# Filler rows skipped in the expert gathers and scatters, list and modulation work moved, and a ninth weight buffer for the second layer's experts

**Trace summary.** How to read it: one execution, slowest core, us unless ns; L and a number is a source line. 1 busy time by engine, 2 the same in 40 slices (tenths; PEclk the granted TensorE clock), 3 DMA queues, 4 the chain that set the end, 5 groups by cost and what they waited for, 6 DMA issues and landing times.

```text
span 1210.2 us, 12002 instructions
## 1 busy us (share of the span) xinstructions
PE 1017.3 (84%) x4600; PEld 486.8 (40%) x4600; DVE 382.3 (32%) x841; ACT 270.4 (22%) x488; POOL 167.5 (14%) x161
## 2 busy tenths in 40 slices
PE   5799989999799997887828999997786978877783
PEld 3244436443544343333315546444564433332333
DVE  2189898212441111101114103427215111100113
ACT  3304555316101010000115002224431000000003
POOL 2006890000211111111100000000002111001000
PEclk9799999999699999989968999999896999888896
DMA  9984635817799999999865223001133999999953
GB/s 323 389 307 164 238 121 214 306 69 315 253 341 386 380 384 384 405 391 406 339 228 203 70 69 139 34 37 70 70 139 131 367 392 393 411 395 401 412 251 113
DMA packets 64517, 315.82 MB, mean 261 GB/s; under 512 B 4538, under 2 KB 4883, under 8 KB 52162
## 3 DMA queue, kind: packets, MB, share of 16 engines
q1 hardware_dynamic: 56192, 290.47, 62.6%
q0 software_dynamic: 6752, 20.05, 4.9%
q10 hardware_dynamic: 1506, 4.38, 0.9%
HBM read 301.33 MB, written 13.55 MB: 260 GB/s over the span
## 4 chain that ended last, share of the span: by engine, by line
PE 51%; DMA 24%; issue 7%; POOL 7%; DVE 5%; ACT 4%; SPq 2%; POOLq 0%; PEldq 0%; DVEq 0%; ACTq 0%
DMA ring<-in_moe_w_up 16%; PE ps L768 13%; PE ps L983 7%; POOL V L567 6%; PE ps L979 5%; PE ps L956 5%; DMA H<-in_moe_w_up 4%; PE ps L667 3%; PE ps L784 3%; PE ps L1040 3%; PE ps L680 2%; DVE ps L1683 2%; DMA ring<-in_ada_w 2%; SPq L483 2%; PE ps L697 1%
## 5 line engine op out<-in xcount | busy, mean ns | idle before, releaser
L768 PE MATMUL ps<-ring,UB 128*64 128x512 f32 (+1 forms) x1136 | 273.2, 561 | 51.4 <-DMA ring<-in_moe_w_up 32.4
L768 PEld LDWEIGHTS ps<-ring,UB 128*64 128x64 f32 (+1 forms) x1136 | 92.3, 136 | 177.7 <-issue 168.9
L1564 DVE COPY V<-ps 128x384 f32<-128x384 f32 (+1 forms) x32 | 15.7, 491 | 393.8 <-PE ps L667 393.8
L575 POOL DMA_INDIRECT UB<-token_rows,idx x32 | 29.5, 923 | 711.2 <-DVE idx L1474 309.9
L1683 DVE SCALAR_TENSOR_TENSOR ps<-UB,cw,ps 128x512 f32<-128x512 f32 (+1 forms) x174 | 117.0, 710 | 3.3
L919 PE MATMUL ps<-H,ring 128*128 128x512 f32 x256 | 113.5, 602 | 1.8 <-ACT H L1126 1.8
L1160 ACT ACTIVATE V<-ps 64x512 f32<-64x512 f32 (+1 forms) x46 | 24.1, 525 | 352.9 <-PE ps L768 352.8
L784 PE MATMUL ps<-ring,V 128*64 128x512 f32 (+1 forms) x544 | 97.0, 535 | 2.5 <-issue 2.0
L983 PE MATMUL ps<-H,ring 128*128 128x256 f32 (+1 forms) x256 | 88.7, 500 | 6.4 <-ACT H L1126 5.4
L567 POOL TENSOR_TENSOR V<-V,zrow 128x512 f32<-128x512 f32 x60 | 76.4, 1273 | 100.2 <-ACT zrow L1221 91.7
L768 PE MATMUL ps<-W,UB 128*64 128x512 f32 (+1 forms) x160 | 67.7, 603 | 15.5 <-DMA ring<-in_moe_w_up 14.4
(11 more groups left out here) (229 smaller groups left out, 1071.4 us busy)
## 6 DMA issues: line engine op xcount, KB each, us to landing
ring<-in_moe_w_up SPq DMA_DIRECT2D x25, 2048.0 KB, 24.4
ring<-in_moe_w_down SPq DMA_DIRECT2D x24, 2048.0 KB, 29.6
ring<-in_moe_w_gate SPq DMA_DIRECT2D x24, 2048.0 KB, 28.6
ring<-in_ada_w SPq DMA_DIRECT2D x20, 2048.0 KB, 15.9
ring<-in_conv_pw_w SPq DMA_DIRECT2D x6, 2048.0 KB, 19.1
ring<-in_diff_w_qkv SPq DMA_DIRECT2D x6, 2048.0 KB, 17.1
W<-in_moe_w_gate SPq DMA_DIRECT2D x5, 2048.0 KB, 30.9
W<-in_ada_w SPq DMA_DIRECT2D x4, 2048.0 KB, 7.9
```

Of the source, the lines that this page charges most:

```text
L768: mm = pe.matmul(dst, hT[:, b, k * P:(k + 1) * P][:, half_rows(h)], w[:, k, c * n:(c + 1) * n], start=(k == 0), stop=(k == KC - 1))
```

**Timings so far.**

- median of 3 runs: 1214.58 us (1211.54 to 1218.19)
- profiled execution: 1211.93 us, its span 1210.2 us
- granted TensorE clock, mean: 0.922
- TensorE matmul busy: 1017.3 us (84%)
- VectorE, ScalarE, GpSimd busy: 382.3, 270.4, 167.5 us
- bytes moved by DMA: 315.82 MB, mean 261 GB/s
- shares of the chain that ended last: PE 51%, DMA 24%, issue 7%, POOL 7%, DVE 5%

**Reference program.**

```python
D_MODEL, SEQ, CTX_LEN, DEPTH = 1024, 256, 256, 2
N_EXPERTS, N_GROUPS, TOP_K, D_EXPERT = 16, 4, 2, 512

def _moe(h, router_w, router_b, w_gate, w_up, w_down):
    n_tok = h.shape[0]
    scores = jax.nn.sigmoid((h @ router_w).astype(jnp.float32))
    sel = scores + router_b.astype(jnp.float32)
    group_score = jnp.sum(lax.top_k(sel.reshape(n_tok, N_GROUPS, GROUP_SIZE), TOP_K)[0], axis=-1)
    best_group = jnp.argmax(group_score, axis=-1)
    in_group = (jnp.arange(N_EXPERTS) // GROUP_SIZE)[None, :] == best_group[:, None]
    _, idx = lax.top_k(jnp.where(in_group, sel, -jnp.inf), TOP_K)
    wts = jnp.take_along_axis(scores, idx, axis=-1)
    wts = wts / jnp.sum(wts, axis=-1, keepdims=True)
    gates = jnp.sum(jax.nn.one_hot(idx, N_EXPERTS, dtype=jnp.float32) * wts[..., None], axis=1).astype(h.dtype)
    out = jnp.zeros_like(h)
    for e in range(N_EXPERTS):
        a = jax.nn.silu(h @ w_gate[e]) * (h @ w_up[e])
        out = out + gates[:, e:e + 1] * (a @ w_down[e])
    return out

def reference(...):
    ...
    for i in range(DEPTH):
        m_lat = jnp.split((silu_c @ ada_w[i] + ada_b[i])[:, None, :], ADA_CHUNKS, axis=-1)
        h_lat = _modulate(_rms_norm(lat, norm_mix_g[i]), m_lat[0], m_lat[1])
        ...
        lat = lat + m_lat[2] * y_lat
        h2_lat = _modulate(_rms_norm(lat, norm_ffn_g[i]), m_lat[3], m_lat[4])
        ...
        y = _moe(tokens, router_w, router_b, moe_w_gate[i], moe_w_up[i], moe_w_down[i])
        ...
    return _rms_norm(lat, final_norm_g)
```

**Change tried.** The lists now hold each id less 4096 (`FAR`) for a real row, so that a filler row of the list, whose sum is zero, comes out far beyond the last real id once `FAR` is added back. The gathers and scatters are given a bound and skip rows beyond it; the padding rows of `expert_rows` are gone, and in layer 0 the second half is always issued. The three last adaLN pieces are multiplied ahead of the wait for `pair_r`; the lists of output places are made after expert 0's gate and up products, and the arithmetic on them on VectorE is shorter and later. The wait of load 7 of layer 0 for the first two gathers is gone. Layer 1 gets a ninth slot: half of the tile X (the context half, no longer needed), and three areas of 512 columns in `sg`, `cst` and `yrow`. A piece in it arrives by four transfers, and where it lies in X its 512 columns are read as two products of 256.

```diff
@@ -103,9 +103,9 @@
          + [(ada_key(7), 4), (ada_key(8), 5), (ada_key(9), 6), (("pw2", 0, 0), 2), (("pw2", 0, 1), 3)]
          + [(ada_key(g), slot) for g, slot in zip(range(10, 24), (4, 5, 6, 4, 5, 0, 1, 6, 4, 5, 0, 1, 2, 3))])
 SEQ_B = [(("qkv", 0, n), slot) for n, slot in zip((0, 2, 4, 1, 3, 5), (0, 1, 4, 5, 2, 3))] + [(("wo", 0, 0), 0), (("wo", 0, 1), 1)]
-ORDER = [[6, 4, 5, 0, 7, 1, 2, 3], [4, 5, 2, 3, 6, 0, 1, 7]]
+NINTH = RING + 2
+ORDER = [[6, 4, 5, 0, 7, 1, 2, 3], [4, 5, 2, 3, 6, 0, 1, 7, NINTH]]
 SPARE = [(4, 5, 0), (4, 5, 2)]
-HELD = RING - 1
 
 MIX_BLOCKS = (2, 4)
 LAST = KC - 1
...
     for t in range(NT):
-        c[:, C_TOK + t] = t * P + i
+        c[:, C_TOK + t] = t * P + i - FAR
         for k in range(2):
             to = 2 * (t * P + i) + k
-            c[:, C_DST + k * NT + t] = to
+            c[:, C_DST + k * NT + t] = to - FAR
             at = C_REC + (k * NT + t) * REC
             c[:, at] = t * P + i
             for part in range(2):
...
-            c[:, C_WPAD + h * E + e] = (2 + 2 * h) * (2 * NTOK + (e % 2) * P + h * MH) + i
-        rows = (MH, MQ)[h]
-        c[:, C_WROW + 2 * h] = h * MH + i % rows
-        c[:, C_WROW + 2 * h + 1] = i // rows
+        c[:, C_WROW + h] = (2 + 2 * h) * FAR + i // (MH, MQ)[h]
     return c
 
...
         OF = UB[:, 0:HEADS * SEQ]
         aT = [x.rearrange("p (k t) -> p k t", k=NT) for x in (sg[:, :, :].rearrange("p a b -> p (a b)"), zrow[:, :])]
-        adaR = [zrow[:, 0:512], R[:, :], V[:, 3 * D + FE:4 * D]]
-        picks = [zrow[:, :], UB[:, 3 * D:4 * D], UB[:, 2 * D:3 * D]]
+        adaR = [zrow[:, 0:512], R[:, :], sg[:, 1, :]]
+        picks = [zrow[:, :], zrow[:, :], UB[:, 3 * D:4 * D]]
         tap_tmp = zrow[:, :].rearrange("p (b n) -> p b n", b=2)
         diag = H[:, :, :].rearrange("p j t -> p (j t)")[:, 0:TAPS * P].rearrange("p (k n) -> p k n", k=TAPS)
         HR = H[:, 0:4, :].rearrange("p j t -> p (j t)")
...
         Ls = nc.dram_tensor("slot_records", (2 * NTOK, REC), I32, kind="Internal").ap()
 
-        Ys = nc.dram_tensor("expert_rows", (2 * NTOK + 2 * P + 2, D), F32, kind="Internal").ap()
+        Ys = nc.dram_tensor("expert_rows", (2 * NTOK, D), F32, kind="Internal").ap()
 
...
+            eng.wait_ge(w_in[slot], (64 if slot == NINTH else 16) * (n + 1))
+
+        ninth_parts = [(X[:, :, 0:CTX], 0, CTX), (sg[:, 1:2, :], 4 * FE, FE),
+                       (cst[:, C_COS:C_COS + FE].unsqueeze(1), 5 * FE, FE), (yrow[:, :, FE:2 * FE], 6 * FE, FE)]
+
+        def columns(slot, row, n):
+
+            if slot != NINTH:
+                return [(0, slot_tile(slot)[:, row * FE:row * FE + n])]
+            if row < 4:
+                return [(h * CTX, X[:, 2 * row + h, 0:CTX]) for h in range(2)]
+            return [(0, (sg[:, 1, :], cst[:, C_COS:C_COS + FE], yrow[:, 0, FE:2 * FE], yrow[:, 1, FE:2 * FE])[row - 4])]
 
 
         last_read = {}
@@ -500,10 +502,18 @@
                         sp.wait_ge(m.rows_t, 2 * TL[l])
                     if n < RING + 2 and slot == RING and l == 1:
                         sp.wait_ge(o_p, HEADS)
-                    if l == 0 and n == HELD:
-                        for s in m.h_in:
-                            sp.wait_ge(s, 16)
-                    sp.dma_start(slot_tile(slot), expert_srcs(l, e)[k]).then_inc(w_in[slot], 16)
+                    src = expert_srcs(l, e)[k]
+                    if slot != NINTH:
+                        sp.dma_start(slot_tile(slot), src).then_inc(w_in[slot], 16)
+                        return
+                    if PLACE[key][1] == 0:
+                        chunk_done(sp, n_hr, "mix1", KC - 1)
+                        sp.wait_ge(rot_r, 2 * HEADS)
+                        sp.wait_ge(o_p, HEADS)
+                        sp.wait_ge(m.hs_w, 16 * sum(TL))
+                    for part, at, width in ninth_parts:
+                        rows = part.shape[1]
+                        sp.dma_start(part, src[:, at:at + rows * width].rearrange("p (r n) -> p r n", n=width)).then_inc(w_in[slot], 16)
 
                 for n in range(3 * E):
                     load_piece(n)
@@ -574,7 +584,8 @@
                         pool.wait_ge(m.h_t, 2 * (e - 1))
                     pool.indirect_dma_start(
                         hrow[0:M, e % 2, :], None, Hs[:, :],
-                        bass.IndirectOffsetOnAxis(ap=idx[0:M, e:e + 1].bitcast(U32), axis=0)).then_inc(m.h_in[e % 2], 16)
+                        bass.IndirectOffsetOnAxis(ap=idx[0:M, e:e + 1].bitcast(U32), axis=0),
+                        bounds_check=NTOK - 1, oob_is_err=False).then_inc(m.h_in[e % 2], 16)
 
                 pool.wait_ge(m.idx_r, l + 1)
                 pool.wait_ge(m.hs_w, 16 * sum(TL[0:l + 1]))
...
                 for b in range(2):
                     pool.nop().then_inc(m.y_free, 1)
+                load_rows(2)
+                load_rows(3)
                 pool.wait_ge(m.wrow_r, l + 1)
-                pool.wait_ge(m.num_r, l + 1)
...
-                        pool.indirect_dma_start(Yparts[h], bass.IndirectOffsetOnAxis(ap=wrow[:, e, h:h + 1].bitcast(U32), axis=0),
-                                                y_part(e % 2, h), None).then_inc(m.y_out[e % 2], 16)
 
                     for s in m.y_c:
                         pool.wait_ge(s, e + 2)
-                    half(0)
-                    if NH == 2:
-                        n = pool.value_load(numI[0:1, e:e + 1], min_val=0, max_val=2 * NTOK)
-                        with pool.If(n > MH):
-                            half(1)
-                        with pool.Else():
-
-                            at = 2 * NTOK + 2 * P + e % 2
-                            pool.dma_start(Ys[at:at + 1, 0:QW], zrow[0:1, 0:QW]).then_inc(m.y_out[e % 2], 16)
+                    for h in range(NH):
+                        pool.indirect_dma_start(Yparts[h], bass.IndirectOffsetOnAxis(ap=wrow[:, e, h:h + 1].bitcast(U32), axis=0),
+                                                y_part(e % 2, h), None, bounds_check=2 * NTOK * (2 + 2 * h) - 1,
+                                                oob_is_err=False).then_inc(m.y_out[e % 2], 16)
 
...
                     pool.wait_ge(m.y_out[e % 2], 16 * NH * (e // 2 + 1))
                     pool.nop().then_inc(m.y_free, 1)
 
-                load_rows(2)
-                load_rows(3)
@@ -724,6 +725,9 @@
                             mm = pe.matmul(ps[:, 2, u * E:(u + 1) * E], R[:, c0 + u * P:c0 + (u + 1) * P], C(C_SELE, E),
                                            start=True, stop=True)
                         mm.then_inc(m.route_t, 1)
+                if l == 0:
+                    for g in range(21, 24):
+                        ada_rows(g)
                 pe.wait_ge(m.pair_r, l + 1)
 
                 pe.matmul(ps[:, 2, 2 * T * E:3 * T * E], before, pair[:, 0, 0:T, :], start=True, stop=False)
@@ -734,17 +738,16 @@
                     mm = pe.matmul(ps[:, 2, q * T * E:(q + 1) * T * E], ones, pair[:, q, 0:T, :], start=True, stop=True)
                 mm.then_inc(m.rank_p, 1)
                 pe.wait_ge(m.rows_c, 2 * T)
-                for i in range(1 + NH):
+                def row_list(i):
                     pe.wait_ge(m.pick_r, i + 1)
                     for n in range(2 * T):
                         mm = pe.matmul(list_out(i), pick(l, i)[:, n, :], choices(l, min(i, 1))[:, n, :],
                                        start=(n == 0), stop=(n == 2 * T - 1))
                     mm.then_inc(m.list_p, 1)
+
+                row_list(0)
                 if l == 0:
-                    for g in range(21, 24):
-                        ada_rows(g)
                     ada_turn(2)
-                    pe.wait_ge(ada_c, 3)
 
                 def rows_turned(b, s):
 
...
                             n = FE // len(outs)
-                            for c, dst in enumerate(outs):
-                                mm = pe.matmul(dst, hT[:, b, k * P:(k + 1) * P][:, half_rows(h)], w[:, k, c * n:(c + 1) * n],
-                                               start=(k == 0), stop=(k == KC - 1))
+                            for at, w in columns(slot, k, FE):
+                                for c, dst in enumerate(outs):
+                                    own = w[:, c * n:(c + 1) * n] if n < FE else w
+                                    mm = pe.matmul(dst[:, at:at + own.shape[1]], hT[:, b, k * P:(k + 1) * P][:, half_rows(h)], own,
+                                                   start=(k == 0 and at == 0), stop=(k == KC - 1))
                     return mm
 
                 def act_turned(s):
...
-                            mm = pe.matmul(down_out(h)[c * n:(c + 1) * n, :], eaT[:, k * P:(k + 1) * P][:, half_rows(h)],
-                                           down[:, k, c * w:(c + 1) * w], start=(k == 0), stop=(k == FC - 1))
+                            row, first = divmod(k * D + c * w, FE)
+                            for at, own in columns(down, row, FE):
```

(102 more changed lines are left out.)

**After the run.** The edit hardly moved the run time (-0.46%).

| | median | lowest to highest | runs |
|---|---|---|---|
| before | 1215.28 us | 1209.54 to 1223.04 | 20 |
| after | 1210.36 us | 1202.26 to 1216.01 | 20 |

The ratio is 0.9954, with a 95% interval of 0.9937 to 0.9971: 5.6 us off at 1215.28, between 3.5 and 7.7. The profiled execution (span 1200.6 us) is the fastest of the twenty, so the two profiles differ by more than the medians do. One correction to the text on the kernel before: the wait for the first two gathers stood at `n == HELD`, which is 5: the sixth load of layer 0, not load 7. It is called the hold here.

What follows compares the result with a forecast made beforehand. The prediction took the DMA weight stream to bound both expert stages. Layer 1 skip 10.5, layer 0 skip 4.5 and ninth slot 1.3, less 3 for two lists, made 13.3 us off: 1201 us, between 1191 and 1212.

Steps and rivals of the forecast that it cites:

- The weight stream sets the end of both expert stages.: Both expert stages: DMA engines full from 424 to 586 and 960 to 1121 us, TensorE having 27 and 31 us to spare.
- Skipping filler rows frees 7.2 MB and 15 us of that stream.: Gathers and scatters: 4.2 MB or 10.5 us off in layer 1, about 3 MB, counted as 4.5 us, in layer 0.
- the rival that skipped rows still cost their transfer's time: Gathers and scatters: skipping saves no time; with short stretches slowing four pieces, 1226 us; slower by over 0.5% had chance 0.05.
- The lists and adaLN products leave the chain, the first gather lands later, and expert 0 of layer 0 begins about when it did; two lists cost 3 us.: Start of layer 0's experts: 10.39 and 7.82 us leave the chain, expert 0's start stays, two lists behind its products add 3 us.
- The ninth slot gives 5.3 us and nets 1.3.: Layer 1: one more piece lands early, 5.3 us off, against four short-stretch pieces at 0.5 us each and 2 us for first gather.

**Why the forecast had the sign right and the gain more than twice too large.**

The forecast was 1201 us, 13.3 us off. The kernel took 1210.36 us, 5.6 off by the ratio (0.9954, interval 0.9937 to 0.9971); a change of under 0.5% had been given a chance of 0.13. **The main cause: without the wait that kept three weight loads of layer 0 back until the first two gathers had landed, and with their slots freed earlier by the moved adaLN products, those loads shared the DMA engines with the writes of the token rows, which then took 28 us to land instead of 14. The first expert of the layer began 52.7 us after the layer's first load into the ring of weight buffers; with only that wait put back it began after 39.1 us, and the kernel took 1196.3 us, ratio 0.9842, 13.6 us less.**

The steps of the forecast, one by one:

- *The weight stream sets the end of both expert stages.* Right. In the changed kernel the DMA engines are still full from 424 to 586 us (1.00, 396 GB/s) and from 1011 to 1121 us (1.02, 404 GB/s).
- *Skipping filler rows frees 7.2 MB and 15 us of that stream.* Right, and a little small. The queue of gathers and scatters fell from 20.05 to 12.86 MB and by 19.8 us of all engines; with the skip alone on the kernel before it took 1198.88 us, 17 to 19 us less. So the rival that skipped rows still cost their transfer's time fell. In single profiles layer 1's stretch lost 12.0 us, where I had counted 10.5, and layer 0, from the first load into the ring to the read of its output rows, 3.4 us, where I had counted 4.5; where the rest of the 17 to 19 us lies is open.
- *The lists and adaLN products leave the chain, the first gather lands later, and expert 0 of layer 0 begins about when it did; two lists cost 3 us.* This step failed. I saw that the sooner loads would delay the token rows and set that against the shorter chain as a draw. It was no draw: expert 0 began 5.6 us later than before (52.7 against 47.1 us after the first load into the ring), with nothing for TensorE to do but wait. And the draw hid what the moves were worth: with the wait kept, the same moves brought expert 0 forward by 8 us (39.1 against 47.1). What I had priced at +3 us is, by the ratios of the kernels with eight slots and the skip, -5.0 us for the moves, the shorter arithmetic and the always issued second half (0.9844 to 0.9803) and +14.7 us for the missing wait (0.9803 to 0.9924), together +9.7. The two lists behind expert 0's products took 3.67 us, as priced.
- *The ninth slot gives 5.3 us and nets 1.3.* Wrong in sign as far as two pairs of runs tell, small in size: the kernel is about 4 us faster without it (1206.3 against 1210.36 us, and with the wait put back 1192.48 against 1196.3; in each pair the intervals overlap, in both the sign is the same). Beside the slot's first load the first gather of layer 1 takes 6.12 us instead of 2.86, and expert 0 begins 2.6 to 3.0 us later, where I had counted 2. The stream from expert 0 to the last `up` piece is 2.2 us shorter in one pair of profiles and 4.6 in the other; 5.3 less 2 for the short stretches had been counted. The last expert's products take 1.1 and 1.7 us longer, at a lower granted clock (0.71 against 0.81 in the one pair, 0.80 against 1.00 in the other) after a longer idle time of TensorE (3.4 us against 2.9, 3.3 against 1.2), and the issue of the reads behind them 1.0; neither was in my sum. In all the profiles show 2.9 us lost in the pair with the wait and 0.8 in the other; the rest of the 4 us is open. The short stretches hardly lower the rate of bytes: 404 GB/s in 110 us of the full stretch with the wait put back and nine slots, 408 with eight, which is 1 us in 110. The Trainium skill, "DMA: Bandwidth & Descriptors", Specifications, puts the smallest transfer for the full rate at 512 B; stretches of 1 and 2 KiB lie above that, and the trace agrees.

The sum by the ratios, at 1215.3 us: skip -19.0, moves with the wait kept -5.0, the wait removed +14.7, ninth slot +3.6, together -5.6 before rounding. Against the forecast the moves and the wait were 6.7 us worse (+9.7 against +3), the slot 4.9 worse (+3.6 against -1.3) and the skip 4.0 better (-19 against -15). That the kernel was still faster, and the time within 1191 to 1212 us, owes something to luck: the better skip covered part of the missed wait. Each term stands on ratios whose intervals reach some 3 us to either side, so only the first and the third are clear by themselves.

Why an idle start costs its full length: in layer 0 no further weight load can go out until expert 0's products free a slot. In the changed kernel all eight slots had been given their loads by 306.40 us, and SyncE issued nothing until 351.53 us, when expert 0's products were done. In the 138 us from the first load into the ring the DMA engines were 0.82 busy and moved 44.0 MB (319 GB/s), against 0.93 and 49.4 MB (358 GB/s) with the wait put back; that the loads had gone out sooner is counted in this. The 5.4 MB that are missing take 13.6 us at 396 GB/s and have to be moved later. So layer 0, up to the read of its output rows, took 334.8 us instead of 320.4 (with eight slots 338.3 instead of 326.1), and that swallowed what the skip frees there. Loading sooner into slots that nobody could free yet brought nothing.

That the harm comes from sharing, and not from the lack of the wait as such, was tried: with the adaLN products put back behind the first list, and still without the wait, the three loads went out from 320.67 us on. The token rows landed after 13.8 us, but now the first gather shared with the loads and took 10.39 us instead of 4.45, and the kernel took 1202.93 us. In this kernel the loads have to stay clear of both the writes and the gather. The Trainium skill, "DMA: Bandwidth & Descriptors", Queues, rings and completion order, says that each DMA engine goes round the queues it has work for packet by packet. The trace agrees in so far as the token rows did move beside the weights, at 2.1 of the 10.4 MB that went through in their 28.05 us (372 GB/s). That is about what the rows and the four loads hold together (10.5 MB), and with the wait put back 4.2 MB went through in 14.23 us (294 GB/s), the rows and one load. By this estimate the rows landed about when all that had been issued beside them had. Which size of packet each queue had then, no run here shows.

**What to carry to other kernels.**

Before taking a wait off a load, ask which small transfer on the critical path the load will run beside: a big prefetch that went out some 20 us too early doubled here the latency of the writes on which the next stage starts, while its own slots couldn't turn over until that stage had begun. Judge the parts of a bundled change one by one; here skipping the filler rows alone was worth 17 us, and the rest gave some 70% of it back. A further buffer has to be priced at both ends: here it shortened the stream by 2.2 to 4.6 us, but its first load met the gather on which the first product waits, and the last products and reads came out longer too. Whether a later first load would make it pay was not tried.

**What the runs showed of the hardware that was not expected.**

- A skipped row of a gather or scatter doesn't vanish: with the skip alone the queue has 6752 packets, as many as before, with 12.86 MB instead of 20.05, and the page counts 6280 packets under 512 B instead of 4538. The time of the queue still fell with its bytes, from 59.3 to 39.5 us.
- Issuing a ninth piece can hold SyncE for long. The last one, of the changed kernel with the wait put back:

```profile
1106.49 0.38 SPq L519 DMA_DIRECT2D X<-in_moe_w_up  x1
1106.91 25.80 SPq L519 DMA_DIRECT2D sg<-in_moe_w_up  x1
1132.76 1.37 SPq L519 DMA_DIRECT2D cst<-in_moe_w_up  x1
1134.17 0.43 SPq L519 DMA_DIRECT2D V<-in_moe_w_up  x1
```

  The transfer behind the one with 1 KiB stretches took 25.80 us to issue, where the expert loads of 2 MiB in long rows took 0.33 to 1.44 in the same profile. Long rows don't rule out a long issue, though: early in the program one load of adaLN weights took 14.36 us. The DMA engines stayed full meanwhile (1.00 from 1106.5 to 1135 us), so little of the stream's time was lost; whether it is part of what the slot costs was not tried.
